# Norm chains on VectorE in pairs of tiles, and a first product step that takes the contraction tile outermost, high parts first, in PSUM banks of its own

**Trace summary.** How to read it: one execution, slowest core, us unless ns; L and a number is a source line. 1 busy time by engine, 2 the same in 40 slices (tenths; PEclk the granted TensorE clock), 3 DMA queues, 4 the chain that set the end, 5 groups by cost and what they waited for, 6 DMA issues and landing times.

```text
span 1301.3 us, 23005 instructions
## 1 busy us (share of the span) xinstructions
PE 1186.2 (91%) x8597; PEld 1096.6 (84%) x8597; DVE 765.5 (59%) x1018; ACT 584.3 (45%) x942; POOL 287.0 (22%) x510
## 2 busy tenths in 40 slices
PE   6999998997999999799999766799998979999998
PEld 4999897787999999699998322599996779999997
DVE  3685833437888833775545755446535367888533
ACT  5447542445666643423344221154524455666433
POOL 5001201114555520200000111003002125555400
PEclk9999999998999999899999988799998989999999
DMA  9648463842555355355344888747647524554451
GB/s 217 220 130 286 142 215 132 322 141 65 181 165 170 114 166 187 129 161 162 130 141 151 308 304 304 247 162 259 203 153 291 173 97 146 164 172 136 122 158 57
DMA packets 177587, 233.64 MB, mean 180 GB/s; under 512 B 5406, under 2 KB 153258, under 8 KB 177520
## 3 DMA queue, kind: packets, MB, share of 16 engines
q1 hardware_dynamic: 159760, 170.27, 40.9%
q0 software_dynamic: 17760, 62.42, 13.4%
HBM read 207.50 MB, written 25.16 MB: 179 GB/s over the span
## 4 chain that ended last, share of the span: by engine, by line
PE 81%; DVE 8%; DMA 4%; ACT 4%; issue 2%; POOL 0%; DVEq 0%; SPq 0%; ACTq 0%; POOLq 0%
PE ps L406 67%; PE ps L591 5%; DMA raw<-state_retention 2%; DMA out<-raw 2%; ACT wh L326 2%; DVE xT L486 1%; PE ps L1333 1%; DVE wl L329 1%; PE ps L1368 1%; PE ps L1344 1%; PE ps L1232 1%; PE ps L1317 1%; DVE rstd L447 1%; DVE raw L983 1%; DVE hl L464 1%
## 5 line engine op out<-in xcount | busy, mean ns | idle before, releaser
L329 DVE TENSOR_TENSOR wl<-raw,wh 128x2048 fp32r<-128x2048 f32 (+2 forms) x154 | 331.6, 2153 | 315.8 <-ACT wh L326 315.8
L406 PE MATMUL ps<-hh,wh 128*128 128x288 f32 x1600 | 484.7, 303 | 34.8 <-DVE hl L464 28.2
L406 PE MATMUL ps<-hl,wh 128*128 128x288 f32 x1600 | 477.5, 298 | 0.0
L406 PE MATMUL ps<-hh,wl 128*128 128x288 f32 x1600 | 475.8, 297 | 0.0
L326 ACT ACTIVATE wh<-raw 128x2048 fp32r<-128x2048 f32 (+3 forms) x154 | 277.6, 1803 | 289.5 <-PE ps L406 281.5
L406 PEld LDWEIGHTS ps<-hh,wh 128*128 128x128 f32 x1600 | 304.8, 191 | 41.4 <-issue 33.6
L406 PEld LDWEIGHTS ps<-hh,wl 128*128 128x128 f32 x1600 | 306.6, 192 | 0.0
L406 PEld LDWEIGHTS ps<-hl,wh 128*128 128x128 f32 x1600 | 306.0, 191 | 0.3
L406 PE MATMUL ps<-aH,wh 128*128 128x288 f32 x352 | 104.5, 297 | 0.0
L406 PE MATMUL ps<-aL,wh 128*128 128x288 f32 x352 | 103.8, 295 | 0.0
L406 PE MATMUL ps<-aH,wl 128*128 128x288 f32 x352 | 103.6, 294 | 0.0
(11 more groups left out here) (302 smaller groups left out, 1658.2 us busy)
## 6 DMA issues: line engine op xcount, KB each, us to landing
raw<-w_ffn_up SPq DMA_DIRECT2D x44, 1024.0 KB, 5.1
raw<-w_in_odd SPq DMA_DIRECT2D x24, 1024.0 KB, 5.2
ring<-cache_mem_k POOLq DMA_DIRECT2D x16, 1024.0 KB, 6.7
raw<-state_retention SPq DMA_DIRECT2D x16, 1024.0 KB, 6.9
out<-raw POOLq DMA_DIRECT2D x16, 1024.0 KB, 6.4
raw<-w_ffn_down SPq DMA_DIRECT2D x16, 768.0 KB, 4.4
raw<-w_in_even SPq DMA_DIRECT2D x10, 1024.0 KB, 6.1
raw<-w_ffn_down SPq DMA_DIRECT2D x16, 640.0 KB, 4.0
```

What stands on the lines that cost most here:

```text
L329: e.tensor_tensor(wl[:, c % 2, 0:kn, :], src, wh[:, c % 2, 0:kn, :].bitcast(F32), ALU.subtract).then_inc(lo_ready, 1)
L406: mm = pe.matmul(out, lhsT, rhs, start=(kc == 0 and n_k == 0 and n == 0), stop=(kc == g.nk - 1 and n_k == kn - 1 and n == 2))
```

**Starting point.**

| what | value |
|---|---|
| time, median of 3 | 1301.58 us |
| span of the profiled execution | 1301.3 us |
| TensorE busy | 1186.2 us (91%) |
| VectorE busy | 765.5 us (59%) |
| ScalarE busy | 584.3 us (45%) |
| GpSimd busy | 287.0 us (22%) |
| share of the chain that ended last | PE 81%, DVE 8%, DMA 4%, ACT 4%, issue 2% |
| window 294 to 320 us (attention branch into the feed-forward branch, layer 0) | PE busy 18.55 of 26.00 us, granted clock 0.80 |
| window 524 to 558 us (layer 0 into layer 1) | PE busy 22.98 of 34.00 us, granted clock 0.85 |

**Task.**

```python
for l in range(DEPTH):                                   # DEPTH = 2
    h = rms_norm(x, norm_mix_pre[l]);  m = even_mixer(h) or odd_mixer(h)
    x = x + rms_norm(m, norm_mix_post[l])
    h = rms_norm(x, norm_x_pre[l])
    x = x + rms_norm(cross_attn(l, h, mem_k[l], mem_v[l]), norm_x_post[l])
    h = rms_norm(x, norm_ffn_pre[l])
    f, c = ffn(l, h, ffn_prev[l])
    x = x + rms_norm(f, norm_ffn_post[l])
```

**Modification.** The norm chain: GpSimd's scaling goes, VectorE scales and adds tiles 0 and 1 singly and the other six as three pairs (128x576), with the gain put on by ScalarE when it copies the branch out of PSUM; all `hl` come after all `xT`, and all squares after all `hh`. VectorE adds up more of the squares, so that most `ssq` have two matmuls in place of four. The square root is asked for once before the end of a branch's product, as an operation on one column.

The first step of `in_odd` and of both `up` products takes the contraction tile outermost and all the matmuls on high activations before those on low ones, in banks 2, 3 and 5, 6, and its `ssq` comes after both halves. The split of the weights of the second step is done ahead (`early`). The `ssq` behind K goes behind the first step of V, and the transposes of the convolution state go into the product before.

```diff
         def ssq(pe, n):
-            pe.wait_ge(sum_step, 2 * n + 2)
+            pe.wait_ge(sum_step, 4 * n + 4)
...
-            pe.matmul(ps[:, BN, 0:T], ones[:], acc[:, 1, :], start=False, stop=False)
+            if wide(n):
+                pe.matmul(ps[:, BN, 0:T], ones[:], acc[:, 1, :], start=False, stop=False)
...
-        def add_branch(dve, q, splits, late=True):
+        def add_branch(dve, q, after, middle=None, before=None):
 
             invert(dve, 2 * q + 1)
...
+            pair = lambda x, p: x[:, 2 * p:2 * p + 2, :]
+            dve.wait_ge(m_ready, DT * q + 2)
+            for t in range(2):
+                dve.tensor_tensor(mT[:, t, :], mT[:, t, :], rstd[:], ALU.mult).then_inc(s("scaled_first"), 1)
+                dve.wait_ge(s("scaled_first"), 2 * q + t + 1)
+                dve.tensor_tensor(xT[:, t, :], xT[:, t, :], mT[:, t, :], ALU.add).then_inc(x_ready, 1)
+            for p in range(1, DT // 2 + 1):
+                if p < DT // 2:
+                    dve.wait_ge(m_ready, DT * q + 2 * p + 2)
+                    dve.tensor_tensor(pair(mT, p), pair(mT, p), rstd[:].unsqueeze(1).to_broadcast([P, 2, T]),
+                                      ALU.mult).then_inc(scaled, 1)
+                if p > 1:
+                    dve.wait_ge(scaled, (DT // 2 - 1) * q + p - 1)
+                    dve.tensor_tensor(pair(xT, p - 1), pair(xT, p - 1), pair(mT, p - 1), ALU.add).then_inc(x_ready, 2)
+                if p == 2 and middle:
+                    middle()
+            if before:
+                before()
+            for t in range(DT):
+                gained_low(dve, q + 1, t)
+            after()
+            sums(dve, 2 * q + 2, 0)
+            sums(dve, 2 * q + 2, 1)
+            sums(dve, 2 * q + 2, 2)
...
         def first_step(pe, g, q, pairs, freed, base):
...
+            def high(half, part):
+                for k in range(DT):
+                    if half == 0:
+                        pe.wait_ge(h_hi, DT * q + k + 1)
+                    for j in range(2):
+                        cut = slice(j * P, (j + 1) * P)
+                        for w in part:
+                            pe.matmul(ps[:, FIRST_BANKS[half] + j, 0:T], w[:, (c + half) % 2, k, cut], pairs(k)[0],
+                                      start=w is wh and k == 0, stop=False)
...
+            pe.wait_ge(lo_ready, g.first + 1 + CREDIT)
+            high(0, (wh, wl))
+            low(0)
+            pe.wait_ge(hi_ready, g.first + 2)
+            high(1, (wh,))
+            pe.wait_ge(lo_ready, g.first + 2 + CREDIT)
+            high(1, (wl,))
+            low(1)
+            ssq(pe, 2 * q)
...
-                if q == LAST and (i, half) == (1, 0):
-
-                    act.activation(root[:, 0:1], eps_col, ACT.Sqrt)
+                if q and (i, half) == (1, 0):
+
+                    act.activation(small[:, 7:8], eps_col, ACT.Sqrt)
```

More of the change, by code:

```diff
@@ L335, in tiles_ready, with early, run @@
             e.wait_ge(w_used, i * (2 * g.per) + 2 * c + j + 1 + CREDIT)
-        def run(e, g, high, evac, i0=0, i1=None, hold=0):
+        def early(e, g, high, idx):
+            split(e, *target(g, 0, idx, False), high)
+        def run(e, g, high, evac, i0=0, i1=None, hold=0, done=False):
             i1 = g.steps if i1 is None else i1
@@ L345, in step @@
                         evac(i, idx // g.nk)
-                    if not (last and idx >= g.per - hold):
+                    if not (last and idx >= g.per - hold) and not done:
                         split(e, *target(g, i, idx, last), high)
@@ L373, in products @@
         def products(pe, g, pairs, freed, base, natural=False, i0=0, i1=None, turn=0,
-                     hook=None, need=None):
+                     hook=None, need=None, second=False):
             i1 = g.steps if i1 is None else i1
@@ L387, in step @@
                         t = 2 * half + j
-                        if kc == 0:
+                        if kc == 0 and not second:
                             pe.wait_ge(freed, i * 4 + base + t - 3)
+                        elif kc == 0 and half == 1:
+                            pe.wait_ge(freed, base + t - 1)
                         for n_k in range(kn):
@@ L448, in invert, with gained_high @@
             dve.wait_ge(rstd_ready, n + 1)
-        def gained_high(act, q, squares=True):
+        def gained_high(act, q, with_squares=True):
             gain = gcol("pre", q)
@@ L465, in gained_low @@
                                      in1=hh[:, t, :].bitcast(F32), op0=ALU.mult, op1=ALU.subtract).then_inc(h_lo, 1)
[L467 to L472, removed]
-        def add_branch(dve, q, splits, late=True):
-            invert(dve, 2 * q + 1)
[L477 to L498, removed]
@@ L522, in build, with low @@
         eps_col = small[:, 0:1]
+        FIRST_BANKS = (2, 5)
         def first_step(pe, g, q, pairs, freed, base):
-            products(pe, g, pairs, freed, base, i0=0, i1=1, need=lambda k: pe.wait_ge(h_lo, DT * q + k + 1),
-                     hook=lambda i, idx: ssq(pe, 2 * q) if idx == 0 else None)
+            if q == 0:
+                products(pe, g, pairs, freed, base, i0=0, i1=1, need=lambda k: pe.wait_ge(h_lo, DT * q + k + 1),
+                         hook=lambda i, idx: ssq(pe, 2 * q) if idx == 0 else None)
+                return
+            c = g.first % 2
+            def high(half, part):
[7 more added lines that the diff above has]
+                                      start=w is wh and k == 0, stop=False)
+            def low(half):
+                for k in range(DT):
+                    if half == 0:
+                        pe.wait_ge(h_lo, DT * q + k + 1)
+                    for j in range(2):
+                        mm = pe.matmul(ps[:, FIRST_BANKS[half] + j, 0:T], wh[:, (c + half) % 2, k, j * P:(j + 1) * P],
+                                       pairs(k)[1], start=False, stop=k == DT - 1)
+                        if k == DT - 1:
+                            mm.then_inc(w_used, 1)
+            pe.wait_ge(lo_ready, g.first + 1 + CREDIT)
[7 more added lines that the diff above has]
+            ssq(pe, 2 * q)
         def nothing(*_):
@@ L570, in branch_out_dve @@
         def branch_out_dve(dve, g, q, between=nothing, half_way=nothing):
[L571 to L576, removed]
-            between()
[L578 to L582, removed]
+            run(dve, g, False, nothing, 0, 1)
+            between()
+            for idx in range(g.per):
+                if idx == g.nk - 1:
+                    sums(dve, 2 * q + 1, 0)
+                    half_way()
+                if idx == g.nk:
+                    sums(dve, 2 * q + 1, 1)
+                if idx < g.per - 1:
+                    split(dve, *target(g, 1, idx, True), False)
+            if not wide(2 * q + 1):
+                sums(dve, 2 * q + 1, 2)
         def normed(k):
@@ L906, in dve_odd, with turn @@
             dve.tensor_tensor(cr[:], cs[:], rstd[:].unsqueeze(1).to_broadcast([P, 2, T]), ALU.mult).then_inc(s("cr_ready"), 1)
-            def turn(dst, i0):
+            def turn(dst, i0, first=False):
                 def evac(i, half):
-                    pair = ps[:, 2 * half:2 * half + 2, 0:T]
+                    bank = FIRST_BANKS[half] if first else 2 * half
+                    pair = ps[:, bank:bank + 2, 0:T]
                     tiles_ready(dve, g, i, half, 1)
@@ L920, in turn @@
                 return evac
-            run(dve, g, False, turn(mT, 0), 0, 2)
+            run(dve, g, False, turn(mT, 0, first=True), 0, 1, done=True)
+            run(dve, g, False, turn(mT, 0), 1, 2)
             run(dve, g, False, turn(sq, 2), 2, 4)
@@ L1169, in pe_odd @@
             first_step(pe, g, 3 * l, normed, s("z_ready"), CREDIT)
-            products(pe, g, normed, s("z_ready"), CREDIT, i0=1, i1=4)
+            products(pe, g, normed, s("z_ready"), CREDIT, i0=1, i1=2, second=True)
+            products(pe, g, normed, s("z_ready"), CREDIT, i0=2, i1=4)
             def naturals(i, idx):
@@ L1563, in _ @@
             split(act, order[0], 0, 0, True)
-            gained_high(act, 0, squares=False)
+            gained_high(act, 0, with_squares=False)
             split(act, order[0], 0, 1, True)
@@ L1605, in _ @@
                 split(act, *target(gk, 0, 1, False), True)
-                gained_high(act, q + 1)
-                run(act, gk, True, keys_out, 1, 2)
+                keys_out(1, 0)
+                split(act, *target(gk, 1, 0, True), True)
+                gained_high(act, q + 1, with_squares=False)
+                keys_out(1, 1)
+                split(act, *target(gk, 1, 1, True), True)
+                squares(act)
+                run(act, G["v", l], True, natural_out("v", vN), 0, 1)
                 take_root(act, 2 * q + 2)
-                run(act, G["v", l], True, natural_out("v", vN))
+                run(act, G["v", l], True, natural_out("v", vN), 1, 2)
                 for r in range(4):
@@ L1617, in _, with states_turned @@
```

(56 more changed lines are left out.)

62 lines of the change are left out of this document (35 added, 27 removed).

**Effect.** Run time went down by 1.2%.

The kernel takes 1283.93 us, the median of 4 runs (1283.46 to 1286.67); before it takes 1301.49 us in the same rounds. The ratio is 0.9877, 95% interval 0.9860 to 0.9894: 17.6 us less. The profiled executions spanned 1301.3 and 1281.5 us, 19.8 us apart.

A forecast was written before the change was run, and what follows sets the result against it. TensorE was taken to bound the kernel, except at joints where it waits for the norm chain. Gains of 3 x 5 + 2 x 3 - 1 = 20 us gave 1281.5 us, between 1273 and 1291; faster 0.93.

The forecast's parts named there:

- 15 us at the hard joints: Three joints, into both feed-forward branches and into layer 1: each keeps 4 to 6 us, summed as 3 x 5.
- The inverted root about 1.3 us sooner: First feed-forward joint: asking for the root earlier and shortening the sum of squares brings the inverted root about 1.3 us sooner.
- The first product 1.5 us after the inverted root: First feed-forward joint: with high parts first, TensorE's first product needs one scaling, add and copy, about 1.5 us, not 4.1.
- The half ends some 5 us sooner: First feed-forward joint: VectorE finishes the low tiles about 10.7 us after the root, the half just behind, some 5 us sooner.
- 2 to 3 us given back at the third step: Hard joints: PSUM is emptied only after both halves and their sum; the third step waits for low weights, losing 2-3 us.
- Each light joint about 3 us: Two joints under the memory products: each keeps about 3 us, its wait of 2.4 us and one shorter sum.
- Transposes under 1 us each: The moved transposes cost under 1 us each; the sum subtracts 1 us.
- The way to end slower: VectorE starts each product some 8 us behind, never catches up; hard joints lose about 1.5 us net: 1306 us; slower 0.04.

**Why the prediction was right, and which of its terms were not.**

The kernel became 17.6 us faster, and the forecast was 20 us, within its range. The cause: TensorE bounds the kernel, and the change takes waits away from it at the five joints between branches, 8.8 us at the two under the memory's products (the light ones) and 8.0 us net at the three that go straight into a product (the hard ones, one of which moved by 1.6 us between two traces with nothing altered in it), in traces that are 19.8 us apart. The mechanism was forecast, but that the sum came so near is in part luck. The terms that were forecast, 15 us at the hard joints, 6 at the light ones and 1 lost to the transposes, came out as 8.0, 8.8 and 1.9 us, 14.9 us in place of 20. The other 4.9 us of the traces lie where nothing was forecast, and part of them is not settled as a gain. Two things in the change carry this. With only the old order of the first step's matmuls put back the three hard joints lost 10.8 us and the kernel took 1295.6 us. With only the next norm's sum of squares put back behind the memory's K product the two light joints lost 17.1 us and it took 1304.2 us, slower than before. The two costs don't add up to the gain: each piece also keeps the rest of the change from doing harm. The norm chain in the title, moved off GpSimd and paired, is worth 1.4 us at the joints: with the scaling back on GpSimd the kernel took 1286.4 us. The root asked for earlier, the weight split done ahead and the new banks were not put back alone.

Point by point.

**"The inverted root about 1.3 us sooner", by the table load and the shorter sum: right in kind, half in size.** From the last square's start to the end of the inversion the first feed-forward joint took 4.55 us before (295.19 to 299.74) and 3.87 after (288.24 to 292.11), 0.7 us less. The table load of 1.23 us is off the path, but the sum, which it had covered, now stands there.

**"The first product 1.5 us after the inverted root" in place of 4.1: right.** It was 1.8, and 4.5 before.

**"The half ends some 5 us sooner" (the first half of the product's first step): right in size, wrong in what sets it.** It ended 11.7 us after the inverted root, 16.2 before. The low tiles were forecast to end 10.7 us after the root and to set the end; they ended 9.3 us after it (301.37 us), and the half 2.4 us later. TensorE's own matmuls set it: from 293.8 to 303.7 us it was busy 9.41 of 9.90 us at a granted clock of 0.68.

**"2 to 3 us given back at the third step": the mis-sized term of the hard joints.** It was 4.2, 2.9 and 3.2 us. The reason forecast, that PSUM is emptied only behind both halves and their sum, was the right one at the two feed-forward joints. With the sum and the first emptying moved ahead, the first tile left PSUM at 311.87 in place of 316.72 us, TensorE's wait for low weights at the third step fell from 2.44 to 0.24 us, and the joints got 4.4, 0.7 and 2.3 us back. The 0.7 us are the joint into layer 1, where most of the loss stays unexplained. What the forecast left out is that the wait costs more than itself: the first 17 matmuls behind it take 3.8 us at a granted clock of 0.55, and the next 32 take 4.0 us at 1.00. With gains up to the second step of 5.3, 6.9 and 6.0 us in place of 7, a hard joint keeps 2.7 us on average, where 4 to 6 were forecast: 8 us in place of 15.

**"Each light joint about 3 us": too little, and it made up for 2.8 of the 7 us that the hard joints fell short.** They brought 4.4 us each. TensorE's wait of 2.4 us for low weights under K was counted, and one shorter sum. Not counted was the slower weight chunk behind the wait, 7.51 us before, at a mean granted clock of 0.77, and 5.92 after at 1.00. Why the wait goes is the queue on VectorE: with GpSimd's scaling back and two low tiles ahead of the weight split again, the wait returned with 2.28 us; with the scaling alone back it was 0.26 us.

**"Transposes under 1 us each": right,** 0.95 us twice; but the term of 1 us in the sum stood for both, where 1.9 us were lost.

**Not forecast:** 1.4 us at the last product, where 12 matmuls of row sums no longer stand between TensorE's products. The traces' 1.9 us at the start and 1.6 us in layer 0's attention are in the span too. At the start, kernels with nothing altered there came 0.06 to 1.95 us later than the changed one, so that part is not settled as a gain. The attention stretch (from the end of `xq` to `xo`) was 57.7 us in the changed kernel's trace, 57.7 to 57.8 in five of the six experiments', but 58.9 in the sixth, against 59.3 before; what of it is the change's stays open. In layer 1 the same stretch took 58.1 to 59.5 us in the eight traces.

**The way to end slower** that was named, VectorE falling behind for good, did not come: after the third step the lead, by which a matmul comes earlier than before, stays flat (8.07 us from the first up product's third step to the end of `down`). What would have made the change slower is the next norm's sum of squares left behind K (1304.2 us), and the forecast named it nowhere.

The shared path of VectorE and GpSimd played a small part. Before, VectorE's operations took 1.04 us beside GpSimd's scaling and 0.51 without it. The Trainium skill ("SBUF — State Buffer", section "SBUF: two separate sides") says that the two share a port pair by an exclusive lock, so that the loser blocks for a whole instruction; the trace agrees in kind, with these 1.04 and 0.51 us. But in the changed order this rate was not what TensorE waited for: the scaling back on GpSimd cost 1.4 us. What it cost in the old order, where the first low part stood behind three such adds, no run shows.

**What to carry to other kernels.**

Where a joint stalls the engine that bounds the kernel, order the queue of the engine that feeds it by what is needed first: a weight split put behind two low tiles cost 3.4 to 3.5 us a joint. When a producer is made to start a consumer sooner, look at what empties the consumer's output: here more than half of what an early start won (10.3 of 18.3 us) was lost two steps later, and 7.4 us of it came back when the sum that the emptying waits for, and the first emptying, were moved ahead. And compare traces by where the same piece of work stands, since sums of waits (7.1 and 7.2 us here) hide that one wait has gone and another has come.

**What the runs showed of the hardware.**

A wait of 2.4 us in the midst of dense matmuls was at times enough for the clock to fall from its level of 2.4 GHz: granted clock 1.00 up to it, 0.77 in the 7.5 us behind it in one place and 0.55 in 3.8 us in another, and 1.00 again after that. This added 1.6 us to a wait of 2.4. It is not certain to happen. Of the ten waits of 2.28 to 2.44 us in the products of the eight traces, eight were followed by a granted clock of 0.55 to 0.61 over 3.8 us and two by 1.00. One of the two, of 2.39 us with the low parts ahead of the split, stood at the same third step, and that joint was 1.4 us shorter. The Trainium skill ("TensorE: Matmul & The Clock Gate", section "Part 1: The HAM clock gate") describes the lower level as the default, which activity releases; the trace agrees, with the clock back at 1.00 behind 3.8 us of matmuls at 0.55.

The stretch in which the retention states are loaded was, with the same code in it, 121.3 us long in one run and 131.6 us in another: 10.3 us, more than half of the whole effect studied here. TensorE's waits for the states were 7.6 us in the first and 16.6 us in the second.
